# Issuing the loads and stores of the residual stream from ScalarE's queue in an eight-core decoder trunk

**Profile.** The page is one execution under the profiler, slowest core; times in us unless marked ns, Lnnn a source line. Parts: engine busy times, 40 slices in busy tenths (PEclk is TensorE's granted clock), DMA queues, the critical chain, the costliest instruction groups (busy, mean ns, idle before and its releaser), DMA issues.

```text
span 2715.5 us, 44474 instructions; the slowest of 8 cores (2681.8 to 2715.5 us)
## 1 busy us (share of the span) xinstructions
PE 2440.2 (90%) x12944; PEld 1141.4 (42%) x12944; DVE 1595.1 (59%) x2284; ACT 1380.7 (51%) x2706; POOL 983.8 (36%) x1106
## 2 busy tenths in 40 slices
PE   1878998989898989989989999999899899999997
PEld 0323343434343434444444454444444444444443
DVE  5654757575757575845646547438347456465473
ACT  2534545454545454554546546537546556465462
POOL 2341626262626261421224325316215223243151
PEclk6889999999999999999999999999999999999998
DMA  8499959585969584526424526346246246244252
GB/s 199 81 220 251 205 172 204 172 188 165 212 163 213 166 211 143 201 81 197 152 75 159 174 72 214 122 124 209 76 139 204 83 138 198 75 162 140 90 198 95
DMA packets 63018, 430.56 MB, mean 159 GB/s; under 512 B 6976, under 2 KB 6976, under 8 KB 24768
## 3 DMA queue, kind: packets, MB, share of 16 engines
q1 hardware_dynamic: 56592, 386.29, 44.9%
q0 software_dynamic: 6192, 41.42, 11.3%
HBM read 418.25 MB, written 73.40 MB: 181 GB/s over the span
## 4 chain that ended last, share of the span: by engine, by line
PE 74%; DMA 12%; ACT 7%; issue 4%; DVE 1%; POOL 1%; ACTq 0%; DVEq 0%; SPq 0%; POOLq 0%
PE ps L318 38%; PE ps L350 18%; DMA wslot<-wbf 7%; PE ps L438 4%; PE ps L511 4%; PE ps L463 4%; DMA wslot<-wall 2%; PE ps L301 2%; ACT win L637 2%; DMA wbf<-wslot 2%; ACT sq L553 1%; ACT win L646 1%; PE ps L410 1%; PE ps L479 1%; PE ps L471 1%
## 5 line engine op out<-in xcount | busy, mean ns | idle before, releaser
L318 PE MATMUL ps<-hn,wslot 128*128 128x512 bf16 x5632 | 1245.9, 383 | 85.5 <-DMA wslot<-wbf 55.0
L796 DVE SCALAR_TENSOR_TENSOR ta<-ps,par_s,ta 128x511 f32<-128x511 f32 (+1 forms) x1408 | 961.8, 742 | 320.7 <-ACT ulast L600 280.4
L318 PEld LDWEIGHTS ps<-hn,wslot 128*128 128x128 bf16 x5632 | 553.9, 99 | 771.3 <-issue 125.6
L595 ACT ACTIVATE ta<-ps,par_s 128x512 f32<-128x512 f32 x704 | 543.2, 777 | 533.8 <-PE ps L318 533.2
L350 PE MATMUL ps<-actb,wslot 128*128 128x512 bf16 x2816 | 654.3, 384 | 20.7 <-POOL actb L973 20.1
L973 POOL TENSOR_TENSOR actb<-ta 128x512 bf16<-128x512 f32 x352 | 451.5, 1283 | 465.5 <-ACT ta L585 459.6
L350 PEld LDWEIGHTS ps<-actb,wslot 128*128 128x128 bf16 x2816 | 266.5, 99 | 351.0 <-issue 62.8
L963 POOL TENSOR_TENSOR ta<-ta,corr 128x4 f32<-128x4 f32 x308 | 100.9, 327 | 741.9 <-DVE ta L796 741.3
L553 ACT ACTIVATE sq<-h 128x512 bf16<-128x512 f32 x320 | 185.6, 621 | 292.3 <-PE ps L301 128.0
L1053 POOL TENSOR_TENSOR win<-win,etab_s 128x512 bf16<-128x512 f32 x120 | 138.7, 1156 | 345.8 <-ACT win L637 345.8
L585 ACT ACTIVATE ta<-ta 128x512 f32<-128x512 f32 x352 | 223.7, 636 | 56.2 <-POOL ta L963 47.8
(11 more groups left out here) (67 smaller groups left out, 1396.9 us busy)
## 6 DMA issues: line engine op xcount, KB each, us to landing
wslot<-wbf SPq DMA_DIRECT2D x205, 1024.0 KB, 7.3
wslot<-wbf SPq DMA_DIRECT2D x120, 704.0 KB, 4.5
wbf<-wall POOLq DMA_DIRECT2D x21, 1024.0 KB, 17.9
h<-x SPq DMA_DIRECT2D x16, 1024.0 KB, 21.6
hmid<-h SPq DMA_DIRECT2D x8, 2048.0 KB, 15.4
h<-hmid SPq DMA_DIRECT2D x16, 1024.0 KB, 12.9
out<-h SPq DMA_DIRECT2D x8, 2048.0 KB, 9.4
wslot<-wall POOLq DMA_DIRECT2D x11, 1024.0 KB, 22.2
```

Source lines behind the costliest of these rows:

```text
L318: mm = pe.matmul(ps[ch % 6][:, :], wslot[s][:, kc * 512 + sub * 128: kc * 512 + sub * 128 + 128], hn[:, kc, :], start=(kc == 0), stop=(kc ...
L595: act.activation(out=TA[k % 4][:, ag, :], in_=ps[ch % 6][:, :], func=AF.Identity, bias=pc(cb_col(l, jj, ag)), scale=pc(cw_col(l, 2, jj, ag ...
L796: dve.scalar_tensor_tensor(out=TA[k % 4][:, ag, sh:512], in0=ps[ch % 6][:, 0:512 - sh], scalar=pc(cw_col(l, tap, jj, ag)), in1=TA[k % 4][: ...
```

**Starting point.**

| | before |
|---|---|
| time, median of 3 runs | 2718.69 us (2712.57 to 3007.62) |
| the profiled execution: its time | 2716.57 us |
| the profiled execution: span of the slowest core | 2715.5 us |
| spans of the eight cores | 2681.8 to 2715.5 us |
| TensorE busy | 2440.2 us (90%) |
| VectorE / ScalarE / GpSimd busy | 1595.1 / 1380.7 / 983.8 us |
| hardware DMA queue (q1) | 386.29 MB, 44.9% of the 16 engines' span |
| GpSimd's DMA queue (q0) | 41.42 MB, 11.3% |

**Task.**

```python
def reference(x, ...):                       # x: (8, 4096, 1024) f32
    h = x
    for i in range(2):
        hn = rms_norm(h, norm_mix[i])
        if i == 0:
            mix = pool_mixer(hn, ...)        # causal window means 2/4/8/16, minus hn, 256x256 matmuls
        else:
            mix = swa_sink_attention(hn, ...)  # window 128, 16 heads, 4 kv heads, ALiBi, sinks
        h = h + mix
        hn = rms_norm(h, norm_ffn[i])
        h = h + conv_glu_ffn(hn, ...)        # 1024 -> 2 x 2816, causal conv of width 3, a * silu(g), 2816 -> 1024
    return rms_norm(h, norm_f)
```

**Modification.** The functions that load and store `h` move from SyncE's program to ScalarE's, and are called from its in-projection loop over the 22 column pairs `jj`: in steps 1 to 8 the store comes before pair 1 and the load before pair 9, in steps 9 to 15 before pairs 12 and 20. The first three loads of `x` stay on SyncE. The last store comes at the end of ScalarE's program. The semaphores waited on are the same.

```diff
         def sync_program():
-            def load_h(f): ...
-            def store_h(f): ...
+            def load_x(f):
                 for half in range(2):
...
             for i in range(NPIECE0, len(order)):
                 kind, f, k = order[i]
-                if kind == "in" and f >= 1:
-                    if f - 1 < NT:
-                        if k == 4:
-                            store_h(f - 1)
-                        if k == 7 and f >= 1 and f + 2 < NF:
-                            load_h(f + 2)
-                    elif k == 9:
-                        store_h(f - 1)
-                if kind == "q" and k == 1 and f - 2 >= NT and f + 1 < NF:
-                    load_h(f + 1)
...
-            store_h(NF - 1)
...
         def scalar_program():
+            def load_h(f):
+                act.wait_ge(st_h[f % 3], 16 * (f // 3))
+                if f >= NT:
+                    g = f - NT
+                    act.wait_ge(st_h[g % 3], 16 * (g // 3 + 1))
+                src = x_d[f] if f < NT else h1_d[f - NT]
+                for half in range(2):
+                    act.dma_start(out=hb[f % 3][:, 4 * half:4 * half + 4, :],
+                                 in_=src[:, 2048 * half:2048 * half + 2048]).then_inc(l_h[f % 3], 16)
+
+            def store_h(f):
+                if f < NT:
+                    act.wait_ge(v_y, 8 * f + 8)
+                    act.dma_start(out=h1_d[f], in_=hb[f % 3][:, :, :]).then_inc(st_h[f % 3], 16)
+                else:
+                    if f < NF - 1:
+                        act.wait_ge(g_fin, 8 * (f - NT) + 8)
+                    else:
+                        act.wait_ge(v_fin, 8)
+                    act.dma_start(out=out_d[f - NT], in_=hb[f % 3][:, :, :]).then_inc(st_h[f % 3], 16)
...
             def in_projection(l, f):
+
+                out_at, in_at = (1, 9) if f <= NT else (12, 20)
                 for jj in range(FC):
                     k = 22 * f + jj
+                    if f > 0 and jj == out_at:
+                        store_h(f - 1)
+                    if f > 0 and f + 2 < NF and jj == in_at:
+                        load_h(f + 2)
                     if k >= 4:
                         act.wait_ge(g_act, k - 3)
...
+            store_h(NF - 1)
```

More of the change, by code:

```diff
@@ L214, in sync_program @@
         def sync_program():
[L215 to L221, removed]
-                for half in range(2):
[L223 to L235, removed]
+            def load_x(f):
+                for half in range(2):
+                    sp.dma_start(out=hb[f][:, 4 * half:4 * half + 4, :],
+                                 in_=x_d[f][:, 2048 * half:2048 * half + 2048]).then_inc(l_h[f], 16)
             def piece_free(i):
@@ L251, in sync_program @@
             sp.dma_start(out=par[:, :], in_=par_d[:, :]).then_inc(l_par, 16)
-            load_h(0)
+            load_x(0)
             for i in range(NPIECE0):
@@ L258, in sync_program @@
                 if i == 1:
-                    load_h(1)
+                    load_x(1)
                 if i == 10:
-                    load_h(2)
+                    load_x(2)
             for i in range(NPIECE0, len(order)):
                 kind, f, k = order[i]
-                if kind == "in" and f >= 1:
-                    if f - 1 < NT:
-                        if k == 4:
-                            store_h(f - 1)
-                        if k == 7 and f >= 1 and f + 2 < NF:
-                            load_h(f + 2)
-                    elif k == 9:
-                        store_h(f - 1)
-                if kind == "q" and k == 1 and f - 2 >= NT and f + 1 < NF:
-                    load_h(f + 1)
                 off, ncols = COLS[kind, 0 if f < NT else 1, k]
```

**After the run.** The edit saved 0.71% of the run time.

| | before | after |
|---|---|---|
| time, median | 2718.69 us | 2697.14 us |
| ratio after / before | | 0.9929, 95% interval 0.9913 to 0.9945 |
| profiled execution: time | 2716.57 us | 2700.09 us |
| profiled execution: span of the slowest core | 2715.5 us (core 5) | 2698.7 us (core 2) |
| spans of the eight cores | 2681.8 to 2715.5 us | 2672.2 to 2698.7 us |

A forecast was written before the change was run, and what follows sets the result against it. The prediction took TensorE to bound the kernel. Waits of 52.7 us plus 9 us of clock made 62 us; three quarters, 46 us, off 2718.69 us gave 2672 us, range 2645 to 2712 in 8 of 10 cases.

The forecast's parts named there:

- The room: First-layer in-projection, 200 to 1100 us: TensorE idle 52.7 us in nine waits for weight pieces, the most to be won there.
- 9 us of lowered clock: In-projection matmuls after the gap: 97 took 0.228 us each against 0.213 before it; 1.5 us per step, about 9 us.
- the way to a slower kernel: ScalarE blocks at its load, PSUM fills, seven steps lose some 8 us more each: about 2775 us; slower by over 2%: 0.06.
- three quarters of 62 us, 46 us: Whole gain: full recovery 52.7 + 9 = 62 us, cut to three quarters because three queues share saturated engines.
- the loss comes from order: First-layer in-projection: bandwidth short for some 66 us, but the loss laid to the x load issued before pieces needed sooner.
- the 8.86 us: TensorE's loss per step at the in-projection's wait for pieces; the change should take most of it over six steps.
- behind both transfers: SyncE's queue in one step: pieces from 828.06 us on wait behind the 2 MB store and the 2 MB load.

**Why the prediction was partly right and its size wrong.**

Right: the place. The room was put into steps 1 to 6 of the first layer, 52.7 us of TensorE's waits for weight pieces and 9 us of lowered clock. The measured gain lies there: on the slowest core these six steps took 821.4 us before and 803.0 us after, and everything from step 7 on takes 1643 us both times.

Right: the way to a slower kernel, ScalarE held up at its load until the store has landed, didn't occur. A store to `hmid` landed within 13.5 us of its issue and the load came some 28 us after it; ScalarE issued the load of step 4 without a wait and went on 0.2 us later.

Wrong: the term "three quarters of 62 us, 46 us". Measured were 21.6 us, about a third. The waits fell by 14.6 us, from 52.7 to 38.1 us, and the six steps by 18.4 us, which leaves 3.8 us for the clock and all else. The step that failed is that the loss comes from order, 2 MB of `h` ahead of the pieces on one queue, and that a queue of its own therefore takes most of the 8.86 us from every step.

The main cause, of the stall and of what the change left of it, is the 22 weight casts on GpSimd's queue, and the runs show it. With the casts left out, the kernel with `h` on SyncE took 2658.23 us and the one with `h` on ScalarE 2658.16 us (ratios 0.9833 and 0.9832 to the kernel before), the stall was gone in both, steps took about 126 us, and the change was worth nothing. The casts cost the kernel before some 46 us there (about 2704 us with them, 2658 us without), and the change could only win back the part in which `h` made their hold worse.

The trace of before could have told this. Its step 7 has no casts, but `h` goes ahead of the pieces on the one queue as in steps 1 to 6 (the load 21 us into the step), and its 352 in-projection matmuls run without a gap. Two readings were off besides. The pieces from 828.06 us on weren't behind both transfers: the store, issued at 801.23 us, landed 15.5 us later, before the load was issued at 821.56 us. And of the 52.7 us, 7.48 us is the wait at the start of step 1, which stayed with the change (8.50 us) and without the casts (6.94 us).

How the casts hold the pieces back was read from traces and not tested by itself. A piece no longer waits behind 2 MB of `h`, but it is one of three sharers of engines that are full, and the prediction, which took three quarters without a number behind it, didn't ask what share it gets. From 694 to 706 us of after the casts sent 107 packets, `h` 109, the pieces 92, and a cast's packet held an engine 0.96 us, a piece's 0.49 us. The pieces got 59 GB/s where TensorE uses about 151. The Trainium skill's page "DMA: Bandwidth & Descriptors", section "Queues, rings and completion order", says that each engine takes turns between the queues that have work, packet by packet. The near-equal counts of this stretch agree, though that page's packet is a group of descriptors and the profile's holds some 8 KB; from 676 to 682 us, with 76 packets of a cast and 15 of the pieces, the turns weren't equal.

Which part the change won shows in the steps. In the mean over the eight cores the two steps with three casts (3 and 6) fell from 132.9 to 126.9 us, nearly all of their stall; steps 2, 4 and 5, with four, fell only from 134.9 to 133.0 us, and on the slowest core still took 134.5 to 136.0 us. A cast takes 18.6 us to land: four, 16 to 18 us apart, follow each other without a gap in which the pieces could catch up. That the gaps decide wasn't tried with casts spread in another way. In the second measurement of the changed kernel, where its ratio was 0.9953, the steps with four casts won about as much in all as those with three.

That most of the gain is the queue's and not that of the load's later issue, some 11 us, was shown by two runs. With the load on ScalarE but as early as before, the ratio was 0.9951 (0.9931 to 0.9970), beside 0.9953 for the changed kernel measured with it. With the load later on SyncE's one queue it was 0.9984 (0.9970 to 0.9999). That later load cleared the steps with three casts too (126.6 us in the mean, 131.3 us before), but the steps with four became longer (135.7 us, 134.0 us before), where the changed kernel's became shorter (131.1 us).

SyncE's own time is no rival. It never waited for a store to land before a load, and before and after its load of `h` in step 5 it issued the pieces 6.9 us apart, as TensorE freed the slots.

The page "DMA: Bandwidth & Descriptors" of the Trainium skill, section "Issuing engines are not separate DMA queues", says that issuing from several engines only saves issue time. Without casts the runs agree (0.9833 and 0.9832). With the engines full it is too narrow, and the measurement decides: the load at the same time from another engine's queue gave 0.9951. That the order in which a transfer is served behind others makes the difference is the reading that fits; it was not isolated.

Open: how much of the gain is the store's. With only the loads on ScalarE the ratio was 0.9947, but its interval, 0.9892 to 1.0002, is too wide to tell. One trace of each points to the loads as the larger part: steps 1 to 6 took 788.3 us in the mean over the cores with the loads alone moved, 800.5 us before and 782.3 us with both.

**What to carry to other kernels.**

Here a queue of its own took a transfer out from behind another, but the engines stayed full where the stall is (0.98 to 1.01 busy in each 10 us from 675 to 725 us of after). Where that is so, ask what else holds the engines, and how many packets, of what length, each queue sends. Before the loss is put down to the transfer ahead in the queue, look for a step with the same order in which another sharer is absent: here step 7, without casts and without a stall. The casts were the cause, and they ran on the queue that the change didn't touch.

**What the runs showed of the hardware that wasn't expected.**

Packets of the casts, f32 to bf16 by DMA, held an engine 0.96 us each where those of weight pieces, some 8 KB as well, took 0.49 us in the same stretch (694 to 706 us of after). In the stretch of before from 838 to 848 us it was 1.05 and 0.50 us, so two queues with 100 packets each split the engines 65.6% to 31.5%. The casts at the start of the kernel before, which write into SBUF, took 0.85 us a packet with hardly any other traffic (60 to 120 us), so sharing with other queues isn't all that makes them long; whether the conversion or the doubled bytes read does wasn't tried.

A queue of its own for `h` did bring the pieces in sooner, from 260 to 1060 us 9.6 us after issue in the median and not 13.9 us, but not where it counted: the two pieces issued from 694 to 706 us of after, just ahead of the stall of step 4, took 26.9 us in the median.
